# A mixture-of-experts layer on one core: expert rows gated at eviction and added into DRAM by accumulating scatters

## Chip, cores and metric

One NeuronCore of a Trainium2 chip runs the whole layer. The metric is the device time of one execution in microseconds (us), the median of the runs shown.

## What is computed

The kernel is one layer of an encoder trunk: a token mixer, a cross-attention, a mixture of experts and a last RMSNorm, for 512 tokens of 1024 channels in float32. The change concerns the experts and what follows them. A router picks 4 of 32 experts for each token, so 2048 rows go through an expert; each row is weighted by its gate and added to its token.

```python
def moe_ffn(h, w_router, b_router, w1, b1, w2, b2):
    ...
    top_val, top_idx = lax.top_k(logits, TOP_K)        # TOP_K = 4 of 32
    gate = jax.nn.softmax(top_val, axis=-1)
    ...
    def expert_block(args):
        xb, e = args
        hc = xb @ w1[e] + b1[e]                        # 1024 -> 2048
        ...
        return act @ w2[e] + b2[e]                     # 1024 -> 1024
    ...
    y_assign = yrows[row] * sorted_gate[:, None]
    out = jax.ops.segment_sum(y_assign, sorted_tok, num_segments=T)
x = x + moe_ffn(rmsnorm(x, g_moe), ...)
return rmsnorm(x, g_final)
```

## The kernel before

**Stages.** The dense part (projections, attention, retention, cross-attention, router) takes the first 700 us. Then come 32 expert steps, and then a tail that gathers, sums, normalises and stores.

**Expert weights.** Each expert has 12 chunks of 1 MB (8 of w_exp_in, 4 of w_exp_out). SyncE loads all 384 of them in the order of use into 20 slots of SBUF (`load`, L524). A slot is refilled when `w_used` says that TensorE has left it. The first refills wait for `order_ready`: the order of the experts is worked out on VectorE (L1413 to L1436), by their counts of tokens.

**One step p on TensorE** (`step`, `up`, `x_turn`, `index`, `down`, `act_turn`): `up(p)` multiplies the step's rows by w_exp_in (L2001), `x_turn(p+1)` transposes the rows of the next expert (L1959), `index(p+2)` finds the tokens of the one after (L1949, eight bf16 products with the 0/1 table `pick`), `down(p-1)` multiplies by w_exp_out (L2025), `act_turn(p)` transposes the activation (L1969). A step has g = 3 or 2 groups of 32 rows, that is 96 or 64 places, in the rhythm 3, 3, 2. Places that no token fills are computed like the others. The products of an expert run in four column tiles of TensorE, so a result lies in PSUM as 32 partitions for each quarter s of the 1024 channels.

**The other engines in a step.** ScalarE evicts the result of `down` into `y_sb` (`y_evict`, L1030, L1031) and sends all 96 or 64 places to the DRAM tensor `y_main` with four plain DMAs on its own queue (`y_send`, L1037). VectorE forms the activation (`swiglu`), turns the found token numbers into `idx` (`index`, L1410) and makes the next `pick` (`choose`, L1396). GpSimd copies two small selectors and issues the gather of the token rows of a coming expert from `h_rows` (`gather_rows`, L666).

**Tail.** VectorE has worked out for each token in which rows of `y_main` its four expert rows lie (`place_rows`). GpSimd issues sixteen indirect gathers of 128 rows each (`early_row`, L714), once the step before the last has left its weight slots. VectorE multiplies twelve of them by their gates and adds them to the residual `res` (`add_row`, L1618); TensorE does the other four as products with a diagonal matrix of gates (`last_rows`, L2071). The last expert never goes to DRAM: `last_down` (L2049), eviction to `y_last` (L1070) and a product with its gates (`own_rows`, L2065) put its share into PSUM. Then, for each of four tiles of 128 tokens, VectorE adds PSUM to `res` (`add_last`, L1634), ScalarE squares and sums, VectorE scales (L1645), and SyncE stores (L580).

```python
            for u in range(TT * TOPK):
                early_row(u)
...
                if t == TT - 1:
                    dve.wait_ge(last_done, 1)
                else:
                    dve.wait_ge(own_done, t + 1)
                    dve.wait_ge(row_used, TOPK * (t + 1))
```

Of the kernel before, what the change touches and what calls it, by code (L numbers as in the profile page):

```python
# [23 lines left out]
P = 128  # L24
T = 512
# [22 lines left out]
LAST_ROW = BIG * CAP + (SMALL - 1) * LOW  # L48
# [10 lines left out]
ROWS = 8  # L59
# [34 lines left out]
def sorted_place(m, i):  # L94

    return (m * 2 + 2, m * 2 + 3, m + BIG)[i]
# [57 lines left out]
def constant_tables():  # L154
# [26 lines left out]
    tok = np.zeros((P, TT, 2), np.float32)  # L181
    tok[:, :, 0] = P * np.arange(TT)[None, :] - 2 * T
    tok[:, :, 1] = i[:, None]
    return {"c_mats": mats, "c_rot": rot, "c_dec": dec.astype(np.float32), "c_tok": tok.reshape(P, 2 * TT)}


def layer_kernel(nc, x, mem, w_in, w_sb_o, w_ret_o, w_mix_out, w_cq, w_ckv, w_co,
# [7 lines left out]
    y_main = nc.dram_tensor("y_main", [LAST_ROW, D], F32, kind="Internal").ap()  # L195
    y_big, y_small = y_main[0:BIG * CAP, :], y_main[BIG * CAP:LAST_ROW, :]
    y_over = nc.dram_tensor("y_over", [(NC - NE) * CAP, D], F32, kind="Internal").ap()

    with ExitStack() as ctx:
# [14 lines left out]
        spare = sb("spare", [P, 12 * CAP])  # L214
# [89 lines left out]
        for name, n in (("top", 32), ("topi", 32), ("idxf", 16), ("gate", 16), ("gsum", 4), ("grec", 4), ("nmax", 4),  # L304
                        ("rk", 16), ("jj", 16), ("rowf", 16), ("rowi", 16), ("oh", 512), ("sel", 128),
                        ("rank", 128), ("slot", 128), ("cnt", 32), ("slots", TT * NC), ("brt", 32), ("tabi", 32),
                        ("nov", 1), ("tokf", 2 * TT),
                        ("jm", 16), ("gate2", 16), ("rowj", 16), ("key", 32), ("ord", 32), ("base", 32), ("shift", 32),
                        ("apart", 16), ("glast", 4), ("rlast", 4), ("tmpl", 16)):
            names[name] = w_(at, n)  # L310
            at += n
# [7 lines left out]
        rowi, rowj = names["rowi"].bitcast(U32), names["rowj"].bitcast(U32)  # L319
        oh = names["oh"].rearrange("p (t k e) -> p t k e", t=TT, k=TOPK)  # L320
        oh2 = moe[:, 1792:2304].rearrange("p (t k e) -> p t k e", t=TT, k=TOPK)
        sel = names["sel"].rearrange("p (t e) -> p t e", t=TT)
        rank = names["rank"].rearrange("p (t e) -> p t e", t=TT)
# [8 lines left out]
        place_n = moe[:, 3872:3872 + NE]  # L332
# [26 lines left out]
        def held(s):  # L359
# [10 lines left out]
        gate_d = [names["oh"][:, P * k:P * k + P] for k in range(TOPK)]  # L370
        y_rows = [held(down_chunk(n, q) % SLOTS)[:, D * a:D * a + D] for n in (NE - 3, NE - 2) for q in range(W2) for a in range(2)]
# [45 lines left out]
        bias_turn, at_made, at_kept, y_third, y_kept, y_stored, order_ready = (  # L417
            sem(n) for n in ("bias_turn", "at_made", "at_kept", "y_third", "y_kept", "y_stored", "order_ready"))
        row_in = [sem(f"row_in{n}") for n in range(TT * TOPK)]
        row_used, f_last = sem("row_used"), sem("f_last")  # L420
        zero_ready, zero_stored, pool_turn, over_used = (sem(n) for n in ("zero_ready", "zero_stored", "pool_turn", "over_used"))
        last_used, diag_ready = sem("last_used"), sem("diag_ready")
        zero_x = sem("zero_x")
        pickl_ready, gl_made, gl_kept, last_done, own_done = (
            sem(n) for n in ("pickl_ready", "gl_made", "gl_kept", "last_done", "own_done"))
# [85 lines left out]
        def _(sp):  # L511
# [63 lines left out]

            sp.wait_ge(route_done, 2)
# [4 lines left out]
            with sp.If(n > 0):  # L581
                sp.wait_ge(row_used, (TT - 1) * TOPK)
                with sp.Fori(0, OVER) as j:
                    with sp.If(j < n):
                        b = sp.value_load(table[0:1, bass.ds(j, 1)], min_val=0, max_val=OB - 1)
                        sp.wait_ge(w_used, j * EC + (DP + NE * EC))
                        for c in range(EC):
                            load(b % NE, c, c)
                sp.wait_ge(stored[0], 32)
# [11 lines left out]
        def _(pool):  # L601
# [97 lines left out]

            step(0, 0, 1, CYCLE[0])  # L700
            step(1, 1, expert_at(2), CYCLE[1])
            with pool.Fori(0, CYCLES - 1) as m:
                four = [expert_at(m * 3 + (2 + i)) for i in range(4)]
                for i in range(3):
                    step(m * 3 + (2 + i), four[i], four[i + 1], CYCLE[(i + 2) % 3])
            four = [expert_at(NE - 3 + i) for i in range(3)]
            step(NE - 3, four[0], four[1], CYCLE[2])
            pool.wait_ge(sel_used, NE - 1)
            bias_on(four[1], four[2])
            bias_of(sel_last, four[2])  # L710
            pool.wait_ge(w_used, DP + down_chunk(NE - 2, W2))
            pool.wait_ge(y_stored, (NE - 1) * 64)
            def early_row(u):
                pool.indirect_dma_start(out=y_rows[u], out_offset=None, in_=y_main,  # L714
                                        in_offset=bass.IndirectOffsetOnAxis(ap=rowi[:, u:u + 1], axis=0)
                                        ).then_inc(row_in[u], 16)

            for u in range(TT * TOPK):
                early_row(u)
# [4 lines left out]
            with pool.If(n > 0):  # L724
# [3 lines left out]
                nc.gpsimd.memset(xrows, 0.0).then_inc(zero_ready, 1)  # L728
                pool.wait_ge(zero_stored, 16)
# [1449 lines left out]
```

## Time and profile before

| | us |
|---|---|
| median of 3 runs | 1763.63 (1761.3 to 1763.95) |
| profiled execution | 1762.6 |
| its span | 1760.8 |
| TensorE matmuls busy | 1688.6 (96%) |
| VectorE busy | 459.5 (26%) |
| ScalarE busy | 385.3 (22%) |
| GpSimd busy | 111.3 (6%) |

The profiled execution is 1.0 us below the median, and 1.8 us longer than its span. All times inside the program are counted from the start of the span. The page also cuts the span into 40 slices: from the 18th slice (748 us) to the last but one the DMA engines are busy in nine tenths or more, at 386 to 418 GB/s, and TensorE is too. An engine's busy share says nothing of what ends a wait; that is read from the views whose rows stand below.

### The profile page before, as it was taken

The numbers are of one execution on the slowest core, as the hardware profiler recorded it, in microseconds if no ns is written. First come the engines' busy times: TensorE is split into PE (matmuls) and PEld (weight loads), VectorE is DVE, ScalarE is ACT, GpSimd is POOL, SyncE is SP. The second block draws the span as 40 slices with busy tenths as digits, with TensorE's granted clock in tenths as the row PEclk, the third lists the DMA queues.
The fourth block names the chain that finished last, engine by engine and source line by source line (L and its number), as shares of the span: only waits on it lengthen the run. The fifth ranks groups of instructions, "written<-read, shape, count | busy, mean of one in ns | idle before, by whom it ended". The sixth has DMA issues, their size and how long they took to land.

```text
span 1760.8 us, 36114 instructions
## 1 busy us (share of the span) xinstructions
PE 1688.6 (96%) x15618; PEld 943.5 (54%) x15618; DVE 459.5 (26%) x857; ACT 385.3 (22%) x602; POOL 111.3 (6%) x189
## 2 busy tenths in 40 slices
PE   7989999999999998999999999999999999999995
PEld 6766887888888766434434343434343334333341
DVE  4354526424645243551000010101010000010006
ACT  5464323433335333001101010000000000001001
POOL 0011300000000010000000000000000000000004
PEclk9999999999999999899999999999999999999998
DMA  6203531224225425799999999999999999999997
GB/s 243 72 24 80 180 99 40 73 97 166 96 84 204 167 99 218 297 386 394 391 411 399 411 398 411 401 408 409 403 410 400 411 410 404 411 410 402 410 418 285
DMA packets 105505, 503.09 MB, mean 286 GB/s; under 512 B 11190, under 2 KB 21974, under 8 KB 55856
## 3 DMA queue, kind: packets, MB, share of 16 engines
q1 hardware_dynamic: 83920, 461.40, 66.4%
q0 software_dynamic: 8128, 26.37, 4.7%
q10 hardware_dynamic: 13312, 13.12, 2.1%
q8 instruction: 125, 2.05, 0.5%
q14 instruction: 20, 0.16, 0.0%
HBM read 486.25 MB, written 15.20 MB: 285 GB/s over the span
## 4 chain that ended last, share of the span: by engine, by line
PE 73%; DMA 11%; SPq 11%; DVE 2%; issue 1%; ACT 1%; POOL 1%; POOLq 0%; ACTq 0%; DVEq 0%
PE ps L2001 22%; SPq L524 11%; PE ps L1689 10%; PE ps L1690 10%; PE ps L1691 10%; PE ps L2025 10%; DMA ring<-in_w_exp_in 4%; DMA moe<-in_w_exp_in 3%; DMA moe<-in_w_exp_out 2%; DMA work<-in_w_exp_in 2%; PE ps L1785 1%; PE ps L1832 1%; PE ps L1852 1%; PE ps L1992 1%; PE ps L1959 1%
## 5 line engine op out<-in xcount | busy, mean ns | idle before, releaser
L2001 PE MATMUL ps<-ring,moe 128*32 128x512 f32 x3296 | 363.1, 593 | 6.4 <-DMA ring<-in_w_exp_in 6.4
L1584 DVE TENSOR_SCALAR moe<-ps 128x768 f32<-128x768 f32 (+1 forms) x32 | 28.0, 875 | 856.4 <-PE ps L2001 856.4
L2001 PEld LDWEIGHTS ps<-ring,moe 128*32 128x32 f32 x3296 | 98.6, 110 | 254.2 <-issue 218.3
L2025 PE MATMUL ps<-ring,moe 128*32 128x256 f32 x3328 | 184.4, 379 | 0.9 <-DMA ring<-in_w_exp_out 0.9
L1122 DVE TENSOR_TENSOR wl<-raw,wh 128x1024 fp32r<-128x1024 f32 x102 | 123.6, 1224 | 231.5 <-ACT wh L765 231.5
L1689 PE MATMUL ps<-oph,wh 128*128 128x512 f32 x384 | 151.8, 395 | 4.6 <-DVE opl L1157 2.2
L765 ACT ACTIVATE wh<-raw 128x1024 fp32r<-128x1024 f32 x102 | 106.9, 1060 | 224.0 <-PE ps L1691 224.0
L1690 PE MATMUL ps<-opl,wh 128*128 128x512 f32 x384 | 150.5, 392 | 0.0
L1691 PE MATMUL ps<-oph,wl 128*128 128x512 f32 x384 | 150.2, 391 | 0.0
L1017 ACT ACTIVATE moe<-ps 128x768 f32<-128x768 f32 (+1 forms) x32 | 23.8, 744 | 571.7 <-DVE moe L1584 571.7
L2025 PEld LDWEIGHTS ps<-ring,moe 128*32 128x32 f32 x3328 | 99.3, 110 | 76.6 <-DMA ring<-in_w_exp_out 1.9
L2001 PE MATMUL ps<-moe 128*32 128x512 f32 x1120 | 125.3, 592 | 1.5 <-DMA moe<-in_w_exp_in 1.5
L2001 PE MATMUL ps<-work,moe 128*32 128x512 f32 x1088 | 120.9, 593 | 4.7 <-DMA work<-in_w_exp_in 4.6
L1689 PE MATMUL ps<-wh,oph 128*128 128x512 f32 x248 | 97.5, 393 | 0.7 <-ACT work L823 0.7
L1690 PE MATMUL ps<-wl,oph 128*128 128x512 f32 x248 | 96.6, 389 | 0.0
L1691 PE MATMUL ps<-wh,opl 128*128 128x512 f32 x248 | 96.5, 389 | 0.0
L1689 PEld LDWEIGHTS ps<-oph,wh 128*128 128x128 f32 x384 | 72.8, 189 | 21.9 <-issue 6.0
L2001 PEld LDWEIGHTS ps<-moe 128*32 128x32 f32 x1120 | 33.5, 110 | 88.9 <-issue 78.6
L1691 PEld LDWEIGHTS ps<-oph,wl 128*128 128x128 f32 x384 | 72.8, 190 | 15.4
L1690 PEld LDWEIGHTS ps<-opl,wh 128*128 128x128 f32 x384 | 72.8, 190 | 14.6
L2001 PEld LDWEIGHTS ps<-work,moe 128*32 128x32 f32 x1088 | 32.0, 110 | 89.2 <-issue 70.7
L674 POOL CAST sel_c<-work 96x32 bf16 (+1 forms) x64 | 16.9, 290 | 902.9 <-DVE moe L1410 853.2
(325 smaller groups left out, 1770.6 us busy)
## 6 DMA issues: line engine op xcount, KB each, us to landing
ring<-in_w_exp_in SPq DMA_DIRECT2D x152, 1024.0 KB, 28.1
ring<-in_w_exp_out SPq DMA_DIRECT2D x78, 1024.0 KB, 28.6
moe<-in_w_exp_in SPq DMA_DIRECT2D x52, 1024.0 KB, 28.4
work<-in_w_exp_in SPq DMA_DIRECT2D x52, 1024.0 KB, 28.6
moe<-in_w_exp_out SPq DMA_DIRECT2D x26, 1024.0 KB, 28.8
raw<-in_w_in SPq DMA_DIRECT2D x25, 1024.0 KB, 5.5
work<-in_w_exp_out SPq DMA_DIRECT2D x24, 1024.0 KB, 27.1
y_main<-moe ACTq DMA_DIRECT2D x88, 96.0 KB, 9.4
```

The source lines that it names most:

```text
L524: sp.dma_start(held(s), expert_chunk(e, c)).then_inc(w_ring[s], 16)
L765: nc.scalar.activation(half_hi(g), raw[:, c % RAW, g % 2 * PC:(g % 2 + 1) * PC], ACT.Copy).then_inc(w_hi, 1)
L1017: nc.scalar.activation(glu_s[:, 0:g], ps[:, 0:g, 0:256].rearrange("p j (n a) -> p j a n", a=2), ACT.Silu, scale=ALPHA).then_inc(s_ready, 1)
L1122: nc.vector.tensor_tensor(half_lo(g), raw[:, g // 2 % RAW, g % 2 * PC:(g % 2 + 1) * PC], half_hi(g), ALU.subtract).then_inc(w_lo, 1)
L1584: nc.vector.tensor_scalar(act_n[:, 0:g], ps[:, 0:g, 256:512].rearrange("p j (n a) -> p j a n", a=2), 1.0 - LIMIT, 1.0 + LIMIT, ALU.max, AL ...
L1689: nc.tensor.matmul(o, a_hi_, b_hi_, start=start, stop=False)
L1690: nc.tensor.matmul(o, a_hi_, b_lo_, start=False, stop=False)
L1691: return nc.tensor.matmul(o, a_lo_, b_hi_, start=False, stop=stop)
L1785: ins = nc.tensor.matmul(ps[:, 2 * (u % RING) + hh, P * (b - kb):P * (b - kb) + n], neg_from_r if b == kb else neg_ones_r, part, start=Fal ...
L1832: nc.tensor.matmul(ps[:, 4 + kb, 0:n], k_r[r:r + 64, h // 2, kb * P:(kb + 1) * P], q_r[r:r + 64, h // 2, kb * P:T], start=True, stop=True) ...
L2001: ins = nc.tensor.matmul(ps[32 * s:32 * s + 32, j, :], xt[:, k, 32 * j:32 * j + 32], w[:, s, :, :], start=False, stop=(k == KT - 1), tile_ ...
L2025: ins = nc.tensor.matmul(y_bank(s, j), at[:, a, j, q, :], w[:, a, s, :], start=False, stop=(q == W2 - 1 and a == 1), tile_position=(0, 32 ...
```

## The change

**What goes.** `y_main` and the four stores of each step, `place_rows` and the tables behind it, the sixteen gathers at the end, the sums on VectorE and the diagonal products on TensorE.

**What comes.** A DRAM tensor `sums` of 512 rows, seen also as 2048 pieces of 256 channels (`sum_parts`). ScalarE stores the residual into it before the experts (`res_store`, four DMAs of 512 KB). `index` finds beside the token number also the gate of each place (a second column, and the gate cut into three bf16 parts, so twelve products and not eight) and keeps both in `found`. `spread` (TensorE, float32, 4g small products) copies token number and gate of each place to the four partitions that hold its four quarters. `now` (VectorE) makes from them the row of `sum_parts` and the scale. `y_evict` (ScalarE) is now g activations with that scale. `scatter` (GpSimd) issues g indirect DMAs of 128 pieces of 1 KB that add into `sum_parts`; a place without a token gets an index beyond the bound, and nothing is moved for it. At the end SyncE loads `sums` back into `res` (`sums_back`), after the scatters of the first 31 experts have landed. The last expert goes as before through `own_rows`.

**What moves.** The gates are normalised before the first expert instead of beside it. `index(1)` moves from ahead of the first `up` to between its chunks, and `index(0)` comes new in its place; the order of the experts, for which SyncE waits, comes behind it on VectorE.

```diff
+    sums = nc.dram_tensor("sums", [T, D], F32, kind="Internal").ap()
+    sum_parts = sums.rearrange("n (s d) -> (n s) d", s=4)
...
+    tok[:, 2 * TT] = 8 * T + i // 32
...
+            def sums_back():
+                for t in range(TT):
+                    sp.dma_start(res[:, t, :], sums[t * P:(t + 1) * P, :]).then_inc(sums_in[t], 16)
+
+            sp.wait_ge(y_stored, scattered(NE - 1))
+            sums_back()
...
+            def scatter(n, g):
+
+                pool.wait_ge(y_kept, n + 1)
+                pool.sem_inc(bias_turn, 1)
+                for j in range(g):
+                    pool.indirect_dma_start(out=sum_parts, out_offset=bass.IndirectOffsetOnAxis(ap=place_now[:, j:j + 1], axis=0),
+                                            in_=y_sb[:, j, :], in_offset=None, bounds_check=4 * T - 1, oob_is_err=False,
+                                            compute_op=ALU.add).then_inc(y_stored, 16)
...
                 for i in range(3):
-                    step(m * 3 + (2 + i), four[i], four[i + 1], CYCLE[(i + 2) % 3])
...
+                    step(m * 3 + (3 + i), four[i], four[i + 1], CYCLE[i])
+                    scatter(m * 3 + (2 + i), CYCLE[i])
...
-            for u in range(TT * TOPK):
-                early_row(u)
+            scatter(NE - 3, groups(NE - 3))
+            scatter(NE - 2, groups(NE - 2))
...
-            def y_evict(n, g, down_end, stores):
+            def y_evict(g, down_end, now):
+                act.wait_ge(now_ready, now)
                 act.wait_ge(w_used, down_end)
...
+                for j in range(g):
+                    ins = nc.scalar.activation(y_sb[:, j, :], ps[:, 4 + j // 2, j % 2 * 256:j % 2 * 256 + 256], ACT.Copy,
+                                               scale=weight_now[:, j:j + 1])
+                ins.then_inc(y_kept, 1)
...
+            def now(n, g, stores=None):
+                dve.wait_ge(spread_done, n + 1)
+                if stores is not None:
+                    dve.wait_ge(y_stored, stores)
+                spread = ps[:, 3, 8:8 + 2 * g].rearrange("p (j v) -> p j v", v=2)
+                nc.vector.tensor_scalar(place_now[:, 0:g], spread[:, :, 0], 4.0, place_base, ALU.mult, ALU.add)
+                nc.vector.tensor_copy(weight_now[:, 0:g], spread[:, :, 1]).then_inc(now_ready, 1)
...
             def add_last(t):
...
+                dve.wait_ge(own_done, t + 1)
+                dve.wait_ge(sums_in[t], 16)
...
-                    for c in range(2):
-                        ins = nc.tensor.matmul(ps[0:32 * g, 3, 0:1], pick[:, t, 0:32 * g], tok_b[:, t, c:c + 1],
...
+                    for c in range(3):
+                        ins = nc.tensor.matmul(ps[0:32 * g, 3, 0:2], pick[:, t, 0:32 * g], column[:, t, c, :],
...
+            def spread(n, g, r, nows, founds):
+
+                pe.wait_ge(found_out, founds)
+                pe.wait_ge(now_ready, nows)
+                for j in range(g):
+                    for s in range(4):
+                        ins = nc.tensor.matmul(ps[32 * s:32 * s + 32, 3, 8 + 2 * j:10 + 2 * j], ident[0:32 * g, 32 * j:32 * j + 32],
+                                               found[0:32 * g, r, :], start=True, stop=True, tile_position=(0, 32 * s),
+                                               skip_group_check=True)
+                ins.then_inc(spread_done, 1)
...
                 up(p, CYCLE[i], p * 2 + 1)
                 x_turn(p + 1)
+                spread(p - 1, groups(p - 1), (p - 1) % 3, p - 1, p + 2)
                 if to_index:
                     index(p + 2, CYCLE[(i + 2) % 3])
                 down(p - 1, groups(p - 1), p * 2)
```

Two places in the order of the instructions carry the steps of the prediction. The first is TensorE in a step with three groups, between the last chunk of `up` and the first chunk of `down`; before, it transposes rows (L1959), indexes (L1949) and starts the bias of `down` (L2016):

```order
L1959 MATMUL ps<-ident,moe 128x96 [waits at_kept,x_in]
L1959 MATMUL ps<-ident,moe 128x96 x7
L1949 MATMUL ps<-moe 64x1 [waits idx_out,pick_ready]
L1949 MATMUL ps<-moe 64x1 x7
L2016 MATMUL ps<-bias_b,sel_c 32x256 [waits sel_ready,y_kept,at_kept]
L2016 MATMUL ps<-bias_b,sel_c 32x256 x11
```

Now (the lines are those of the changed kernel: L1898 `x_turn`, L1887 `spread`, L1877 `index`, L1957 the bias of `down`):

```order
L1898 MATMUL ps<-ident,moe 128x96 [waits at_kept,x_in]
L1898 MATMUL ps<-ident,moe 128x96 x7
L1887 MATMUL ps<-spare,ident 32x2 [waits now_ready,found_out]
L1887 MATMUL ps<-spare,ident 32x2 x11
L1877 MATMUL ps<-spare,moe 64x2 [waits found_out,pick_ready]
L1877 MATMUL ps<-spare,moe 64x2 x11
L1957 MATMUL ps<-bias_b,sel_c 32x256 [waits sel_ready,y_kept,at_kept]
L1957 MATMUL ps<-bias_b,sel_c 32x256 x11
```

Twelve small float32 products and four more of `index` stand in TensorE's queue in each such step. The second place is the end of GpSimd's program; before, after the selectors of the last expert (L674), it issues the gathers of the tail (L714):

```order
L674 COPY sel_c<-work 96x32 [waits sel_used]
L674 ISA
L674 COPY sel_c<-work 96x32 x2
L714 DMA ring<-y_main,work 128x1024 [waits y_stored,w_used]
L714 DMA ring<-y_main,work 128x1024 x15
L721 DMA work<-in_g_final 128x1024 [waits at_kept]
```

Now (L681 the selectors, L712 `scatter`):

```order
L681 ISA [waits sel_used]
L681 COPY sel_c<-work 96x32
L681 ISA
L681 COPY sel_c<-work 96x32 x2
L712 DMA sums<-moe,spare 2048x256 [waits y_kept]
L712 DMA sums<-moe,spare 2048x256 x2
L712 DMA sums<-moe,spare 2048x256 [waits y_kept]
L712 DMA sums<-moe,spare 2048x256 x2
L734 DMA work<-in_g_final 128x1024 [waits at_kept]
```

The sixteen gathers are gone, and the scatters of the last two experts that use DRAM stand there, each behind the eviction that fills `y_sb`.

## Rows read from the trace of the kernel before

**Rows 1.** Windows of core 0: busy time by engine, clock, DMA share, GB/s

```profile
core 0: us, PE busy (x) PEld busy (x) DVE busy (x) ACT busy (x) POOL busy (x), PEclk, DMA share, GB/s
...
705.00:710.00 5.00, 4.08 (x19) 4.09 (x20) 4.05 (x9) 0.00 (x0) 0.00 (x0) 0.50 0.76 314
710.00:715.00 5.00, 5.00 (x47) 5.00 (x47) 0.00 (x0) 0.00 (x0) 0.00 (x0) 1.00 0.00 0
...
1200.00:1300.00 100.00, 100.00 (x1320) 41.53 (x1312) 8.53 (x15) 9.63 (x16) 6.18 (x12) 1.00 1.02 405
...
1500.00:1600.00 100.00, 95.04 (x1172) 36.90 (x1168) 6.96 (x12) 8.67 (x14) 4.57 (x9) 1.00 1.02 408
```

**Rows 2.** Timeline, TensorE: first product of every third step (start us, us)

```profile
845.40 0.61 PE L1992 MATMUL ps<-bias_b,sel_c 96*32 96x512 bf16 x8
936.86 0.61 PE L1992 MATMUL ps<-bias_b,sel_c 96*32 96x512 bf16 x8
...
1302.71 0.62 PE L1992 MATMUL ps<-bias_b,sel_c 96*32 96x512 bf16 x8
...
1493.93 0.62 PE L1992 MATMUL ps<-bias_b,sel_c 96*32 96x512 bf16 x8
1591.29 0.61 PE L1992 MATMUL ps<-bias_b,sel_c 96*32 96x512 bf16 x8
```

**Rows 3.** Waits of TensorE, 760 to 1720 us: us in total, times, longest

```profile
PEld ps L2001 <- DMA ring<-in_w_exp_in: 30.7, 41, 1.9
```

**Rows 4.** Page, DMA queues: packets, MB, share of 16 engines' span

```profile
q0 software_dynamic: 8128, 26.37, 4.7%
q10 hardware_dynamic: 13312, 13.12, 2.1%
```

**Rows 5.** DMA issues: count, KB each, median us from issue to landing

```profile
y_main<-moe ACTq DMA_DIRECT2D x88, 96.0 KB, 9.4
y_main<-moe ACTq DMA_DIRECT2D x36, 64.0 KB, 7.9
...
work<-in_c_dec POOLq DMA_DIRECT2D x8, 128.0 KB, 2.4
```

**Rows 6.** Timeline, all engines, 715 to 725 us

```profile
715.60 0.15 DVE L1410 TENSOR_SCALAR moe<-ps 96x1 uint32<-96x1 f32 x1 [6.41 <-PE ps L1949]
...
724.31 0.96 SPq L524 DMA_DIRECT2D ring<-in_w_exp_in  x2
```

**Rows 7.** Timeline, TensorE: weight loads and products of small tiles

```profile
716.59 0.34 PEld L2001 LDWEIGHTS ps<-ring,moe 128*32 128x32 f32 x8
...
1384.46 0.48 PE L1949 MATMUL ps<-moe 128*96 128x1 bf16 x8
...
1384.87 0.51 PE L2016 MATMUL ps<-bias_b,sel_c 96*32 96x256 bf16 x12
```

**Rows 8.** Timeline, all engines, 1703 us to the end

```profile
1703.22 0.59 ACT L1031 ACTIVATE moe<-ps 128x512 f32<-128x512 f32 x1
...
1718.57 0.97 POOL L714 DMA_INDIRECT ring<-y_main,work  x1 [40.48 <-PE ps L2001]
...
1727.83 1.92 PE L2049 MATMUL ps<-moe 128*32 128x512 f32 x16 [0.25 <-DMA moe<-in_w_exp_out]
...
1729.88 0.60 ACT L1070 ACTIVATE moe<-ps 128x512 f32<-128x512 f32 x1 [7.91 <-PE ps L2049]
1730.53 3.70 PE L2065 MATMUL ps<-moe,spare 64*128 64x512 f32 x16 [0.78 <-ACT moe L1070]
...
1742.90 9.47 PE L2071 MATMUL ps<-ring,work 128*128 128x512 f32 x16 [8.66 <-DMA ring<-y_main,work]
...
1744.71 1.06 ACT L1085 ACTIVATE moe<-work 128x1024 f32<-128x1024 f32 x1 [12.75 <-DVE work L1634]
...
1752.41 1.23 DVE L1634 TENSOR_TENSOR work<-ps,work 128x1024 f32<-128x1024 f32 x1 [1.45 <-PE ps L2071]
...
1755.98 1.28 DVE L1645 SCALAR_TENSOR_TENSOR work<-work,small 128x1024 f32<-128x1024 f32 x1 [0.27 <-ACT small L1088]
```

More of the change, by code:

```diff
@@ L58 @@
 AHEAD = 5
-ROWS = 8
 W1 = KT
@@ L91, in groups, with scattered @@
     return GR if p < 2 else CYCLE[(p - 2) % 3]
-def sorted_place(m, i):
-    return (m * 2 + 2, m * 2 + 3, m + BIG)[i]
+def scattered(n):
+    return 16 * sum(groups(k) for k in range(n))
 def up_chunk(n, c):
@@ L997, in _, with res_store @@
             act.preload_act_table_set("natural_log_exp_and_others")
+            def res_store():
+                for t in range(TT):
+                    act.dma_start(sums[t * P:(t + 1) * P, :], res[:, t, :]).then_inc(res_stored, 16)
+            res_store()
             act.wait_ge(route_done, 1)
@@ new lines, in _, with gates_of, choose_with, index @@
+            chain(nc.vector.tensor_tensor(gate_parts[:, :, 2, :], left, gate_parts[:, :, 1, :], ALU.subtract))
+            chain.wait()
+            def gates_of(e):
+                nc.vector.tensor_copy(column[:, :, :, 1], gate_parts[:, :, :, bass.ds(e, 1)].rearrange("p t g o -> p t (g o)"))
+            def choose_with(c, e, g, table=None):
+                gates_of(e)
+                choose(c, g, table)
+            choose_with(0, 0, groups(0))
+            def index(n, g, r, first=False):
+                dve.wait_ge(idx_done, n + 1)
+                if not first:
+                    nc.vector.tensor_scalar(idx[0:32 * g, :], ps[0:32 * g, 3, 0:1], float(2 * T), None, ALU.add).then_inc(idx_out, 1)
+                nc.vector.tensor_copy(found[0:32 * g, r, :], ps[0:32 * g, 3, 0:2]).then_inc(found_out, 1)
@@ L1421, in _ @@
             chain(nc.vector.tensor_reduce(place, larger, AX.X, ALU.add))
-            index(1, groups(1))
+            index(0, groups(0), 0, first=True)
+            choose_with(1, 1, groups(1))
             chain.wait()
@@ L1550, in overflow @@
+            index(1, groups(1), 1)
+            third = expert_at(2)
+            choose_with(third, third, CYCLE[0])
             def overflow():
@@ L1591, in _ @@
             dve.wait_ge(x_in, 16)
-            index(2, CYCLE[0])
-            choose(expert_at(3), CYCLE[1])
+            index(2, CYCLE[0], 2)
+            fourth = expert_at(3)
+            choose_with(fourth, fourth, CYCLE[1])
             overflow()
@@ L1981, in chunk_in, with up @@
                 return held(c)
-            def up(n, g, sel, first=False, over=None):
+            def up(n, g, sel, first=False, over=None, between={}):
                 pe.wait_ge(xt_kept, n + 1)
@@ L2095, in _ @@
             pe.wait_ge(b_hi, 3)
-            index(1, groups(1), first=True)
-            up(0, groups(0), 1, first=True)
+            index(0, groups(0))
+            up(0, groups(0), 1, first=True, between={1: lambda: index(1, groups(1))})
             x_turn(1, first=True)
@@ L2102, in _ @@
             x_turn(2)
+            spread(0, groups(0), 0, 0, 3)
             index(3, CYCLE[1])
```

341 lines of the change are left out of this document (104 added, 237 removed).

## Prediction, made before the changed kernel ran

> **What bounds the kernel now.** First the windows: from 1200 us on, the DMA engines are at a share of 1.02 and 405 to 408 GB/s in every window, while TensorE's busy time falls from 100.0 of 100 us to 95.0 [rows 1]. So the expert part has two resources near their limit, and the timeline tells which one sets the pace. A cycle of three steps (3, 3, 2 groups) takes 91.46 us from 845.40 to 936.86, and three of them still take 274.4 to 1302.71 (1302.71 less 936.86 is 365.85, four cycles of 91.46). The last full cycle takes 97.36 us, 1493.93 to 1591.29 [rows 2]. 91.46 us is TensorE's own pace; the longer cycles wait for weights, as the waits view says [rows 3]. The weights that landed ahead are used up by about 1300 us, so the DMA engines, full all the time, set when the last product ends. Of waiting there are 14.2 us in the three cycles from 1302.71 to 1591.29 (288.6 less 274.4), and at 5.9 a cycle some 8 us more to the end, 22 us together. Without any wait for weights the last product, which ends at 1729.75 (1727.83 + 1.92 [rows 8]), would end near 1708. That is TensorE's slack. The tail is read from the end of the timeline: sixteen gathers from 1718.57 on, the diagonal products that wait for them until 1742.90, the last addition to the residual at 1752.41, the end at 1760.8 [rows 8].
>
> **The tail, −13.2 us.** Sums, additions on VectorE and the diagonal products go. The last expert's share stays: eviction at 1729.88 for 0.60, then its products, 3.70 us for four tiles, 0.92 each, from 1730.53 [rows 8]. The first tile could be added at 1731.6. VectorE's path to its fourth addition is then three additions of 1.23, two scalings of 1.28, two short pairs of operations of 0.35 and, once, a wait of about 0.7 for the square (1.06) and root on ScalarE; 1731.6 + 3.7 + 2.6 + 0.7 + 0.7 = 1739.3. Before, the fourth addition started at 1752.41 [rows 8]. From there on both go the same way, so 13.2 us are saved, if the sums are back in time. For that the scatter of the 31st expert must land before some 1720 and SyncE's four loads (2 MB, 5 us at 408 GB/s) just behind the last weights. Its result is evicted at 1703.8, 26 us before the last product ends; with 4 us to issue it and the 9.4 us of a store [rows 5] it lands by 1717.2, some 12 us ahead of that product's end [rows 8].
>
> **The DMA engines in the expert part, +17.8 us.** Removed: `y_main`'s stores, 88 × 96 KB and 36 × 64 KB [rows 5], 11.0 of the 13.12 MB of the ScalarE queue. That queue took 2.1% of 1760.8, 37.0 us of all engines [rows 4]; the stores' part is 31.0. They carry 2688 rows, of which many are empty places. Added: the scatters carry only rows with a token, 2048 less the last expert's (at most 64), taken as 2000. At the price of a plain store they would take 31.0 × 2000/2688 = 23.1 us. But each KB added into DRAM is also read there first, and no row shows an accumulating DMA. Lower bound: as a plain store, 23.1, so −7.9 in all; below that nothing speaks for it, since the same bytes are written. Upper bound: read, read and write one after the other, three times, 69.3, so +38.3. The nearest row for reading rows from DRAM is the GpSimd queue, mostly gathers: 4.7% of 1760.8 is 82.8 us for 26.37 MB, 3.14 us a MB [rows 4]. 2000 rows are 8.2 MB: 25.7 us. Store plus read, 48.8, is what I take: 48.8 − 31.0 = +17.8. As the engines are full, this moves the last weight and with it the last product.
> The Trainium skill (Collectives: The Full Stack, "The bandwidth ceiling: the fold count and why AG ≠ RS ≠ AR") says that an add in the DMA path costs no cycles of its own, but two source reads on one read ring, and so halves the rate. By that rule the scatters would cost twice a plain store, 46.2, and the term would be +15.2; no run here shows it yet.
> `res_store` is 2 MB more near 700 us; the engines stand at a share of 0.76 and then 0.00 from 705 to 715 us [rows 1], so it costs nothing. Without that gap it would be 5 us. The loads of `sums_back` stand behind the last weights on their queue.
>
> **The start, +1.2 us.** SyncE's refills begin at 724.31, behind the order of the experts that VectorE works out after L1410 at 715.60 [rows 6]. VectorE now waits for four products more (4 × 0.06) and does a copy, the gates' copy and a `choose` ahead of it: about 1 us. The gates' own normalising (some 4 us) fits into the 6.41 us that VectorE idled before L1410.
>
> **TensorE, 0 while the DMA engines cover it.** `index` grows by four products: eight take 0.48, so +0.24 in each of 30 steps, 7 us. `spread` is 12 or 8 float32 products, each of which the trace counts twice, as with L2001: 24 or 16 pairs of load and product. Price of a pair: 43 ns by the float32 loads (0.34 for 8) and by the bias products (0.51 for 12), 60 ns by `index` (0.48 for 8) [rows 7]. With 21 steps of three groups and 10 of two that is 664 pairs, 29 to 40 us; if the four column tiles overlap fully, a quarter of the dearer price, 10 us. So TensorE gets 17 to 47 us more, 36 taken. Its last product would then end without any wait at 1708 + 36 = 1744, and at 1749 by the DMA engines (1729.75 + 17.8 + 1.2). The DMA engines end last, by 5 us. If they did not, TensorE would give +14.
>
> **The new waits.** `now` makes VectorE wait for the scatter of the step before; behind it stand the next `swiglu` and `index`. The scatter is issued at the end of one `down` and needed at the end of the next, about 31 us later; with 4 us to issue and 8 to 15 to land it never holds. GpSimd's `scatter` waits for the eviction; behind it stands the next gather, whose index comes an `up` later. ScalarE loses four DMA issues a step and gains one short activation: nothing.
>
> **Sum.** −13.2 + 17.8 + 1.2 = +5.8 on the profiled 1762.6: 1768.4. The median of the runs stands 1.0 above: **1769 us**.
>
> **The rivals.** *Cheap adds.* An accumulating KB costs no more than a stored one, below about 60 ns where the store takes 46 (37.0 us × 16 engines / 13312 packets, 44 [rows 4]). For it: reads and writes of an engine may run side by side. Then TensorE decides. With its 36 us the result is +14 − 13.2, about 1765; with the low 17 it ends at 1725, 5 us earlier than before, and the whole is −18, **1746**, faster. It decides at about 35 us of added TensorE work. *Dear adds.* Three passes one after another: −13.2 + 38.3 + 1.2 = +26, 1789, or 1790 by the median. For it: pieces of 1 KB, two thirds of them reads and writes of DRAM. *Adds one by one.* Each engine waits for the round trip of an add before it starts the next. 2000 × 4 pieces over 31 experts and 16 engines are 16 in a row; at the 2.4 us of a short lone copy from issue to landing [rows 5] that is 39 us, plus 5 to issue and evict, against a step of 31 to 32. The eviction waits, and 29 steps of some 12 us more give about 2100. The weights flow on meanwhile, so it shows only above 27 us of landing.
> On this the Trainium skill (DMA: Bandwidth & Descriptors, "Two DMAs through the same engine are not ordered") reports that adds to one row directly behind each other read stale data, and with five packets between them no longer; they overlap, then, which speaks against this rival. No run here shows it.
> *The tail is not saved.* The last scatter or the loads back come late, and the additions wait as they did for the gathers: up to +13 more, 1782.
>
> **Chances.** Forecast 0.41 (its own range 1762 to 1777); cheap adds 0.25 (half at 1746 to 1759, half near 1765); dear adds 0.23; one by one 0.06; late tail 0.05. The range 1752 to 1792 leaves out the lowest of the cheap adds, the one by one and the dearest of the dear. A measurement of this kernel can tell 0.2%, 3.5 us, from no change. Faster: 0.13 of the cheap adds, 0.03 of their upper half, and 0.08 of the forecast if its price is nearer to the store: 0.24. The same: 0.09 and 0.11 of these two, 0.20. Slower: the rest of the forecast, 0.22, and 0.23, 0.06, 0.05: 0.56.
>
> **What would show it.** The GpSimd queue's share of the engines less the gathers gives the price of an add: 48.8 us right, under 25 or near 70 a rival. Cycles of three steps: late ones near 99 us if the DMA engines bound, about 95 throughout if TensorE does. 24 instructions of `spread` in 1.0 to 1.4 us. Fourth addition 9 to 10 us behind the last product, where it was 22.7. Wrong would be an eviction of `y_sb` that waits for VectorE's `now`, or landings over 27 us.

## The result and the profile after

The changed kernel takes **1765.25 us** (median of 13 runs, 1763.22 to 1769.24), the kernel before 1762.89 us on the same chip (13 runs, 1760.82 to 1763.95). The ratio is 1.0021, 95% interval 1.0014 to 1.0028. By the ratio the changed kernel is 3.7 us slower, by the medians 2.4 us; the prediction had named 3.5 us as the least that can be told from no change. The forecast was 1769 us, range 1752 to 1792. The profiled execution took 1763.84 us, its span 1762.0, 1.2 us more than before; what follows accounts for this pair of executions.

The page's DMA queues, columns as in [rows 4]:

```profile
q1 hardware_dynamic: 84496, 463.50, 66.6%
q0 software_dynamic: 17920, 26.22, 6.5%
q10 hardware_dynamic: 1152, 4.19, 0.6%
```

GpSimd's queue (q0) went from 4.7% to 6.5%, although the sixteen gathers at the end are gone; the stores of ScalarE's queue (q10) are gone, and what is left of it are `h_rows` and `res_store`. The single packets of the trace show it sharper: 8036 pieces of 1 KB (all but 16 of them added by the scatters) at 101.7 ns, together 51.1 us of each of the 16 engines, and 1.7 us for the places that are skipped. The 10752 stored pieces before took 46.3 ns, together 31.1 us.

TensorE's step starts, as in [rows 2] (start us, us):

```profile
846.63 0.62 PE L1931 MATMUL ps<-bias_b,sel_c 96*32 96x512 bf16 x8
939.68 0.61 PE L1931 MATMUL ps<-bias_b,sel_c 96*32 96x512 bf16 x8
...
1311.85 0.61 PE L1931 MATMUL ps<-bias_b,sel_c 96*32 96x512 bf16 x8
1409.47 0.61 PE L1931 MATMUL ps<-bias_b,sel_c 96*32 96x512 bf16 x8
1509.60 0.61 PE L1931 MATMUL ps<-bias_b,sel_c 96*32 96x512 bf16 x8
1607.35 0.61 PE L1931 MATMUL ps<-bias_b,sel_c 96*32 96x512 bf16 x8
```

A cycle of three steps takes 93.05 us while weights are ahead, where it took 91.46; from 1312 us on the cycles are 97.6, 100.1 and 97.8 us, where the late ones took 97.4. So the picture is the old one: TensorE's own pace first, the pace of the weights later.

The end, all engines (idle time before, and what ended it, in brackets):

```profile
1706.48 1.57 POOL L712 DMA_INDIRECT sums<-moe,spare  x1 [11.87 <-ACT moe L1037]
...
1722.18 0.22 DVE L1438 TENSOR_SCALAR spare<-ps,work 128x3 uint32<-128x3 f32 x1 [26.56 <-DMA sums<-moe,spare]
1722.50 1.20 ACT L1037 ACTIVATE moe<-ps,spare 128x256 f32<-128x256 f32 x3 [15.70 <-DVE spare L1439]
1724.54 1.55 POOL L712 DMA_INDIRECT sums<-moe,spare  x1 [12.78 <-ACT moe L1037]
...
1738.70 1.95 SPq L578 DMA_DIRECT2D work<-sums  x4
...
1742.88 1.92 PE L1990 MATMUL ps<-moe 128*32 128x512 f32 x16 [1.00 <-DMA moe<-in_w_exp_out]
1744.93 0.60 ACT L1064 ACTIVATE moe<-ps 128x512 f32<-128x512 f32 x1 [8.66 <-PE ps L1990]
1745.58 3.70 PE L2006 MATMUL ps<-moe,spare 64*128 64x512 f32 x16 [0.78 <-ACT moe L1064]
1746.75 2.36 DVE L1570 TENSOR_TENSOR work<-ps,work 128x1024 f32<-128x1024 f32 x2 [11.83 <-PE ps L2006]
...
1753.61 1.22 DVE L1570 TENSOR_TENSOR work<-ps,work 128x1024 f32<-128x1024 f32 x1
...
1757.17 1.29 DVE L1581 SCALAR_TENSOR_TENSOR work<-work,small 128x1024 f32<-128x1024 f32 x1 [0.27 <-ACT small L1082]
```

The last product (`last_down`, L1990) ends at 1744.80 instead of 1729.75 [rows 8], 15.05 us later, and it waits for the last weights, as before. Behind it the tail is short: the fourth addition (L1570) starts 8.8 us after it (22.7 before), the end comes 17.2 us after it (31.05 before). So 13.85 us are saved in the tail and 15.05 lost ahead of it. That is the whole difference of the two profiles: **the gain was given back by the DMA engines**.

The loss can be taken apart, because the trace has for every load sixteen landings (the moments at which a part of it is reported as arrived). They are read here as one for each of the 16 DMA engines. Those of the last weight load (us of the span, worked out from the trace's landing events):

```
                 first    mean     last    last - first
before           1717.0   1721.1   1727.8   10.8
after            1721.6   1733.4   1742.8   21.2
```

The mean says how much work all engines had, the last one when TensorE may go on. The mean moved by 12.3 us, and the engines drifted further apart, which adds 2.7 us (last less mean: 6.7 before, 9.4 after). The windows show the same thing from outside, with the last weight still out:

```profile
core 0: us, PE busy (x) PEld busy (x) DVE busy (x) ACT busy (x) POOL busy (x), PEclk, DMA share, GB/s
...
705.00:710.00 5.00, 3.83 (x18) 3.83 (x19) 4.66 (x17) 1.96 (x7) 0.00 (x0) 0.50 1.02 427
710.00:715.00 5.00, 5.00 (x45) 5.00 (x44) 2.80 (x6) 0.00 (x0) 0.00 (x0) 0.95 0.86 347
...
1715.00:1720.00 5.00, 5.00 (x76) 2.05 (x72) 0.00 (x0) 0.00 (x0) 0.00 (x0) 1.00 1.05 394
...
1725.00:1730.00 5.00, 4.90 (x44) 1.02 (x36) 0.00 (x0) 0.00 (x0) 4.20 (x3) 1.00 0.87 335
1730.00:1735.00 5.00, 1.96 (x19) 0.44 (x17) 1.39 (x2) 0.60 (x1) 0.00 (x0) 1.00 0.67 220
```

From 1725 on some engines have nothing left to do while others still owe weights. The first two lines answer to [rows 1]: `res_store` filled the gap of 0.76 and 0.00.

### The profile page after: what moved, and what is told of

Its sections match the earlier page's. It is cut to its first block, busy times and chain, and to the rows that moved or that the text cites. A ratio compares the mean times of both kernels' runs of the same rounds, so it can differ in the third digit from the quotient of the medians.

```text
span 1762.0 us, 37732 instructions
## 1 busy us (share of the span) xinstructions
PE 1694.8 (96%) x16410; PEld 954.5 (54%) x16410; DVE 439.5 (25%) x917; ACT 391.6 (22%) x632; POOL 225.6 (13%) x257
## 3 DMA queue, kind: packets, MB, share of 16 engines
q0 software_dynamic: 17920, 26.22, 6.5%
## 4 chain that ended last, share of the span: by engine, by line
PE 78%; DMA 11%; SPq 6%; DVE 2%; ACT 1%; issue 1%; ACTq 0%; POOL 0%; DVEq 0%
PE ps L1940 25%; PE ps L1966 11%; PE ps L1618 10%; PE ps L1620 10%; PE ps L1619 10%; SPq L524 6%; DMA ring<-in_w_exp_in 4%; DMA work<-in_w_exp_in 3%; DMA moe<-in_w_exp_in 2%; DMA moe<-in_w_exp_out 2%; PE ps L1714 1%; PE ps L1761 1%; PE ps L1898 1%; PE ps L1781 1%; PE ps L1931 1%; PE ps L1908 1%
## 5 line engine op out<-in xcount | busy, mean ns | idle before, releaser
L1940 PEld LDWEIGHTS ps<-ring,moe 128*32 128x32 f32 x3296 | 98.9, 110 | 256.7 <-issue 225.0
L712 POOL DMA_INDIRECT sums<-moe,spare x84 | 131.1, 1560 | 285.1 <-ACT moe L1037 234.5
L1037 ACT ACTIVATE moe<-ps,spare 128x256 f32<-128x256 f32 x84 | 34.0, 471 | 288.3 <-PE ps L1966 272.6
L681 POOL CAST sel_c<-work 96x32 bf16 (+1 forms) x64 | 17.1, 294 | 528.9 <-DVE moe L1430 492.8
```

What stands on the lines that cost most here:

```text
L712: pool.indirect_dma_start(out=sum_parts, out_offset=bass.IndirectOffsetOnAxis(ap=place_now[:, j:j + 1], axis=0), in_=y_sb[:, j, :], in_off ...
L1037: ins = nc.scalar.activation(y_sb[:, j, :], ps[:, 4 + j // 2, j % 2 * 256:j % 2 * 256 + 256], ACT.Copy, scale=weight_now[:, j:j + 1])
L1940: ins = nc.tensor.matmul(ps[32 * s:32 * s + 32, j, :], xt[:, k, 32 * j:32 * j + 32], w[:, s, :, :], start=False, stop=(k == KT - 1), tile_ ...
```

## Experiments

Two questions were open: what an added piece costs the DMA engines, and whether the end is set by their total work or by the slowest of them. A third is whether the new waits matter. Each kernel ran against the kernel before; ratios are to it.

### Price of the adds: without adding, without data, half the data

```diff
 after_plain:
-                                            in_=y_sb[:, j, :], in_offset=None, bounds_check=4 * T - 1, oob_is_err=False,
-                                            compute_op=ALU.add).then_inc(y_stored, 16)
+                                            in_=y_sb[:, j, :], in_offset=None, bounds_check=4 * T - 1, oob_is_err=False).then_inc(y_stored, 16)
 after_none:
-                                            in_=y_sb[:, j, :], in_offset=None, bounds_check=4 * T - 1, oob_is_err=False,
+                                            in_=y_sb[:, j, :], in_offset=None, bounds_check=0, oob_is_err=False,
 after_half:
-    sum_parts = sums.rearrange("n (s d) -> (n s) d", s=4)
+    sum_parts = sums.rearrange("n (s d) -> (n s) d", s=8)
...
-                                            in_=y_sb[:, j, :], in_offset=None, bounds_check=4 * T - 1, oob_is_err=False,
+                                            in_=y_sb[:, j, 0:128], in_offset=None, bounds_check=4 * T - 1, oob_is_err=False,
```

> The scatters write without adding (left out: the addition; the rows of sums are overwritten). Theory: the price is the read and add of each piece, 102 ns a KB against 46 ns of a stored one; 8036 pieces times 56 ns over 16 engines are 28 us of DMA work less. Then TensorE decides: last product at 1722 to 1728, time 1743 to 1750. Rival: the price is that of scattered pieces of 1 KB, whether added or not; 1763 to 1767, pieces at 95 to 105 ns.

> The bound of the scatters is 0, so that nearly every piece is skipped (left out: the experts' shares of all but one piece, the last expert's excepted); spread, index, now and every issue stay. This shows what TensorE's added work is worth alone: with 17 us of it (0.55 a step) the last product ends at 1722 to 1728 and cycles stay at 93.05 throughout, time 1743 to 1748; with the 36 us that I had predicted 1744 and 1762. If the weights alone already end later, 1735 or more and late cycles over 95.

> Each added piece is 512 B instead of 1 KB, as many pieces as before (left out: half of each expert row; the other half is added at wrong places). If the price is by the byte: pieces at 50 to 60 ns, some 22 us of DMA work less, 1743 to 1749. If it is by the piece: still 90 to 102 ns, 1760 to 1766, and larger pieces would be the way to a faster kernel.

Measured: `after_plain` 1742.76 us, ratio 0.9887 (0.9872 to 0.9902); `after_none` 1741.67 us, 0.9885 (0.9870 to 0.9900); `after_half` 1746.18 us, 0.9914 (0.9899 to 0.9928). `after_none`, step starts and last product:

```profile
1311.97 0.62 PE L1931 MATMUL ps<-bias_b,sel_c 96*32 96x512 bf16 x8
...
1591.10 0.62 PE L1931 MATMUL ps<-bias_b,sel_c 96*32 96x512 bf16 x8
...
1717.06 3.61 PE L1990 MATMUL ps<-moe 128*32 128x512 f32 x32
```

The three cycles from 1311.97 to 1591.10 take 93.04 us each, nothing is waited for, and the last product ends at 1720.67. That is TensorE's own end with all of `spread`, `index` and `now` in place; in the changed kernel the DMA engines end 24 us later. GpSimd's queue on the pages of `after_plain` and `after_half`, with the scatter's row of the former:

```profile
q0 software_dynamic: 9856, 26.21, 4.7%
...
L712 POOL DMA_INDIRECT sums<-moe,spare x84 | 82.8, 985 | 283.4 <-ACT moe L1036 246.0
```

```profile
q0 software_dynamic: 17920, 22.11, 5.5%
```

The same bytes, written without adding, take 4.7% of 1741.6 us, 81.9 us, where the adds take 114.5 (6.5% of 1762.0): 32.6 us are the price of adding, not of scattering. Without the add neighbouring pieces also travel joined (see the end), but that is not what does it: the 200 packets of `after_plain` that hold a single piece (1036 B with three skipped places) took 47.2 ns, where an added piece takes 101.7. The price of an add goes mostly by the byte: an added 512 B takes 64.4 ns, an added 1 KB 101.7 ns, that is, by these two sizes, 27 ns for the piece and 37 for each 512 B. So all three runs put the price on the add. Not every number was met: the times of `after_plain` and `after_none` lie 0.2 and 1.3 us under their ranges, and an added 512 B took 64.4 ns, not 50 to 60. TensorE's pace (1720.67) is what a cheap add would have uncovered.

### Price of the adds: each store, each add twice

```diff
 before_twice:
-                rows = dst.rearrange("(c j t) (s d) -> c s t j d", c=tiles, t=32, s=4)
-                for s in range(4):
+                for to in (dst, copies[dst.shape[0]]):
+                    rows = to.rearrange("(c j t) (s d) -> c s t j d", c=tiles, t=32, s=4)
+                    for s in range(4):
...
 after_twice:
-                for j in range(g):
-                    pool.indirect_dma_start(out=sum_parts, out_offset=bass.IndirectOffsetOnAxis(ap=place_now[:, j:j + 1], axis=0),
+                for to, j in itertools.product((sums, again), range(g)):
+                    pool.indirect_dma_start(out=to.rearrange("n (s d) -> (n s) d", s=4), out_offset=bass.IndirectOffsetOnAxis(ap=place_now[:, j:j + 1], axis=0),
...
-                for t in range(TT):
-                    act.dma_start(sums[t * P:(t + 1) * P, :], res[:, t, :]).then_inc(res_stored, 16)
+                for to, t in itertools.product((sums, again), range(TT)):
+                    act.dma_start(to[t * P:(t + 1) * P, :], res[:, t, :]).then_inc(res_stored, 16)
```

(The waits on the counts of stores and adds are doubled with them.)

> The kernel before with each store of y_main done a second time into a copy in DRAM, 10752 pieces more. By the packets' own time (46.3 ns each) that is 31.1 us more for every engine: last product 31 us later, 1790 to 1796. If a store costs the engines more than its packets show (the price that the change took away would then be more than the 31.0 us of the prediction): over 1798. If stores run partly beside the reads of the weights: under 1788.

> The changed kernel with each scatter done a second time, onto a second copy of the residual in DRAM (2 MB more are stored for it near 700 us, up to 5 us of the engines). The doubled stores put the mean of the last load's landings from 1721.1 to 1742.5, with a start 1.5 us earlier: 22.9 us for 31.1 us of packets, 0.74 of their time. Theory: an added piece too costs the engines about that share of its packet; the scatters' 52.8 us of packets cost 34 (22.9 for the stores they replace, and 11.2 that the landings' mean moved beyond the later start) to 39, so the mean goes from 1733.4 to 1767 to 1777, time 1797 to 1810. Rival A: the full 52.8, mean at 1786 to 1791, time 1815 or more. Rival B: adds to DRAM wait for each other, and twelve in a row hold `now` back: landings over 25 us and steps that wait for them from 900 us on, time over 1830.

Measured: `before_twice` 1794.88 us, ratio 1.0185 (1.0170 to 1.0201); `after_twice` 1821.34 us, 1.0337 (1.0320 to 1.0355). Step starts of the two where weights set the pace:

```profile
1309.40 0.61 PE L1994 MATMUL ps<-bias_b,sel_c 96*32 96x512 bf16 x8
...
1609.79 0.61 PE L1994 MATMUL ps<-bias_b,sel_c 96*32 96x512 bf16 x8
```

```profile
1234.39 0.62 PE L1931 MATMUL ps<-bias_b,sel_c 96*32 96x512 bf16 x8
...
1651.61 0.62 PE L1931 MATMUL ps<-bias_b,sel_c 96*32 96x512 bf16 x8
```

Three cycles in 300.4 us, four in 417.2: 100.1 and 104.3 us a cycle. Once more storing costs 2.7 us a cycle (100.1 less 97.4), once more adding 5.4 (104.3 less 98.9, the mean of the changed kernel's last two). An add costs the engines about twice a store, by this measure and by the packets (101.7 to 46.3 ns, 2.2). `before_twice` hit its time (1790 to 1796) by luck:

```profile
1748.68 3.61 PE L2051 MATMUL ps<-moe 128*32 128x512 f32 x32
1774.38 10.00 PE L2073 MATMUL ps<-ring,work 128*128 128x512 f32 x16 [17.59 <-DMA ring<-y_main,work]
```

Its last product ended at 1752.29, 22.5 us later than before and not 31; the other 9.5 of the 32 us by which its profile is longer came in the tail, where the diagonal products waited 17.59 us for their gathers instead of 8.66.

By the landings of the last load the second stores moved the mean by 21.4 us, and 22.9 with the earlier start; the second adds moved it by 48.3 (to 1781.7), of which up to 7 belong to a later start and the second copy of the residual. The mean lies between theory and rival A. The scatters of the two sets landed in 9.6 and 13.2 us (medians), so rival B (over 25) is out. The whole time, 1821.34, falls into rival A's range, because the last scatter's eviction and landing came late: SyncE's loads were issued at 1797.67, behind the last product (1793.69).

What doesn't close: by these prices replacing the stores by the adds should have moved the mean by 18 to 27 us, and it moved by 11.2 beyond the later start (the late cycles by 1.5 each, some 15 in ten). The kernel before had begun some of its sixteen gathers [rows 8] while its last weights were still landing, but that is not the reason: its sixteenth load from the end landed on average at 1681.2, and the changed kernel's at 1693.8. They were 12.6 us apart already, 37 us ahead of the first gather (1718.57). `after_none` gives a price for the first set of adds: the mean of its last load is 1702.4, 31.0 us ahead of the changed kernel's, with the DMA engines full as well (share 1.02 up to 1690 us). Its refills began 2.8 us earlier, and its 10748 skipped places take 4.8 us more of packets, so the first adds cost 28 to 36 us, where the second ones cost 41 to 48. The stores of the kernel before come out at 17 to 25 us in the same way, near the second stores' 21.4 to 22.9. So it is the first adds that cost less than their doubling says; why stays open.

### Which engine does the work

A place c = 32 j + t of a step is gathered by DMA engine c // (2g), if the gather's rows are dealt out in sixteen equal runs; its four pieces go out from partitions 32 s + t. The table of places (`constant_tables`) fills eight of the sixteen runs first. The trace has no engine numbers, so this was tested by its effect on the sixteen landings.

```diff
 after_even, before_even:
-        order = [c for e in FULL for c in free.pop(e)]
...
+            c = min((c for c in range(32 * g) if c not in order),
+                    key=lambda c: (sum(load.get(k, 0) for k in keys(c, n)), c))
 after_opt:
+            load += SLOW / 1900
...
+                tries[c][c // n] += 0.16
+                tries[c][[c % 32 // 4, c % 32 // 4 + 8]] += 0.204
+            order.append(min(sorted(tries), key=lambda c: round(tries[c].var(), 9)))
 after_tab:
-        mats[10 - g, :, order] = np.arange(32 * g)[:, None]
+        mats[10 - g, :, PLACES[g]] = np.arange(32 * g)[:, None]
```

> Places filled evenly over the sixteen gather groups and over t // 4, t // 8 and t % 16; nothing else changes. Theory: the slowest of the sixteen DMA engines sets the end; in the trace after the change the sixteen landings of the last weight load lie 21.2 us apart (10.7 before), the last one 9.4 us behind their mean. Even places bring them within 10 us and the last product from 1744.8 to 1736 to 1740; time 1757 to 1762. Rival A: the sum of the DMA work sets the end, the landings close up but the last one stays: 1764 to 1766. Rival B: the uneven table makes up for another uneven load that is still there; without it the landings lie over 25 us apart: 1769 or more.

> The same even places in the kernel before, where they reach the gathers alone. If the uneven table itself was the uneven load there too: the landings of the last load go from 10.7 us apart to under 7, time 1757 to 1761. If it makes up for an uneven load of something else (the stores of y_main or the weights): landings 18 us apart or more, time 1767 to 1775. The second is what I expect, since the table is written out by hand.

> The place table is filled by a sum kept for sixteen engines: 0.16 us for a gathered row on engine c // (2 g), 0.204 us for its four added pieces on each of the engines t // 4 and t // 4 + 8, and a head start of 12 to 20 us over the run for the eight engines that the hand-written table spares. Worked out with the same sum, the engines of the changed kernel lie 21.2 us apart (its landings: 21.2), those of this table 7.0, the last 2.9 behind the mean. Theory (the slowest engine sets the end): mean of the last load's landings stays at 1733 to 1734, the last one at 1737 to 1738.5 instead of 1742.8, last product at 1738.5 to 1741, time 1758 to 1761. Rival A (which engine does the work doesn't matter): 1764 to 1767. Rival B (the chain over the last scatter and the loads of sums takes over): last product as in the theory, but first addition over 4 us behind it, 1761 to 1765.

> The first table took too little for the eight spared engines and too much for a gathered row: its landings lay 14.4 us apart, where the sum had said 7.0. A fit of the sum to the landings of five runs gives 16 to 22 us more over the run for engines 5, 6 and 9 to 14, 0.125 us for a gathered row, 0.184 us for its added pieces on each of two engines (the residue is 0.6 us). The table here is searched by that sum: engines 3.9 us apart, the last 1.1 behind the mean. Theory: mean of the last load's landings at 1733 to 1734 in a profile whose expert part starts as in the changed kernel, the last one at 1734.5 to 1737, last product 1737 to 1739.5, 3 to 5 us less than with the first table: 1758 to 1761. Rival: the sum doesn't carry over, the landings stay 13 us or more apart and the time at 1763 to 1765. Rival: the chain over the last scatter holds the first addition back, 1761 to 1763.

Landings of the last load as above, first `up` of the first full cycle (in the two kernels of the table above 845.40 and 846.63), median and ratio:

```
                 first    mean     last   last - first  first up  us        ratio
before_even      1710.1   1719.4   1730.4   20.3         844.43   1765.08   1.0017 (1.0008 to 1.0026)
after_even       1723.6   1733.4   1744.0   20.4         847.85   1766.08   1.0024 (1.0014 to 1.0034)
after_opt        1730.1   1736.2   1744.5   14.4         849.94   1763.49   1.0008 (1.0000 to 1.0017)
after_tab        1729.5   1735.1   1742.7   13.2         847.91   1764.65   1.0018 (1.0009 to 1.0028)
```

`before_even` came out as expected in its landings (18 us or more apart), though its time is 2 us under the 1767 to 1775 that went with them: with the gathers dealt out evenly, eight landings lie at 1710.1 to 1713.8 and eight at 1724.0 to 1730.4, so, in this reading, eight engines have some 15 us more of something else to do, and the written table makes up for it. The same bytes end 2.6 us later at the last landing, and the kernel is about 3 us slower: the slowest engine counts, not the sum. `after_even` missed: it closed nothing. Its landings have the same two halves, and rival B was nearest in kind, though at 20.4 and not over 25 us; its time, 1766.08, is rival A's, whose landings should have closed. The two searched tables close the landings from 21.2 to 14.4 and 13.2 us, but mostly at the early end: the last one, set against the first `up`, comes 1.6 and 1.4 us earlier, not 4 to 8. The sum by which they were searched (7.0 and 3.9 us) doesn't carry over, and both times (1763.49 and 1764.65) missed the 1758 to 1761 expected. So unevenness is a part of the 15.05 us, 2.7 by the table of the result, and the tables won back about half of that at the last landing; what loads the eight engines, and how to even out the last 13 us, stays open.

### The new wait at the end

```diff
 after_end:
+                if after is not None:
+                    pool.wait_ge(y_stored, after)
...
-            scatter(NE - 2, groups(NE - 2))
+            scatter(NE - 2, groups(NE - 2), place_end, y_end, scattered(NE - 2))
...
-            now(NE - 2, groups(NE - 2), scattered(NE - 2))
+            now(NE - 2, groups(NE - 2), None, place_end, weight_end)
 after_opt_end, after_tab_end: the same, with the tables of after_opt and after_tab
```

> Only the last scattered expert gets its own places, weights and row buffer, so that its eviction no longer waits 15.7 us for the scatter before it; GpSimd waits for that instead, ahead of the issue. Theory: that wait cost nothing, since in the changed kernel the first addition waited for TensorE's own rows and not for the sums; the scatter is issued 1 to 3 us earlier and the time stays, 1763 to 1767. Rival: the chain of the last scatter sets the end, 2 us less.

> Both together. If the end of the table's kernel is set by the last product: the same time as with the table alone, within 1 us. If it is set by the chain over the last scatter: 2 to 3 us less than with the table alone, 1756 to 1759.

> The searched table together with the last scattered expert's own places, weights and row buffer. If the chain over the last scatter holds the first addition back with the table alone: 1 to 3 us less than that, 1756 to 1760. If not, the same time as with the table alone.

Measured: `after_end` 1767.44 us, ratio 1.0028 (1.0018 to 1.0037); `after_opt_end` 1763.76 us, 1.0015 (1.0006 to 1.0024); `after_tab_end` 1763.61 us, 1.0001 (0.9991 to 1.0011). The end of `after_end`:

```profile
1717.54 1.20 ACT L1042 ACTIVATE moe<-ps,spare 128x256 f32<-128x256 f32 x3 [10.57 <-PE ps L1971]
1723.20 1.55 POOL L717 DMA_INDIRECT sums<-moe,spare  x1 [11.28 <-DMA sums<-moe,spare]
...
1737.53 2.27 SPq L581 DMA_DIRECT2D work<-sums  x4
```

The eviction goes 5 us earlier, the scatter 1.3 (1723.20 for 1724.54), the loads back 1.2. Of that 1.0 us is the earlier start of this profile (first `up` at 845.65 for 846.63). The last product ended at 1745.76, 1.0 us later, and the time doesn't fall (it lies 0.4 us above the expected 1763 to 1767): the wait of 15.70 us cost nothing, since the first addition waited for TensorE (L2006 in the profile after), not for the sums. With the tables the intervals with and without this edit overlap, so nothing is shown there. By its ratio `after_tab_end` is the best of the versions that leave nothing out, level with the kernel before; none beats it.

## Why the prediction was right, step by step

The result lies 3.8 us below the forecast, in its own narrower range, on the line between the same and slower.

- **The tail, −13.2.** Measured −13.85, and the fourth addition 8.8 us behind the last product, where 9 to 10 were named. The sums were in time, but less early than worked out: the 31st expert was evicted at 1722.50, where 1703.8 had been taken, and the loads back were issued at 1738.70, 6 us ahead of the last product's end.
- **The DMA engines, +17.8.** The mechanism was right; the size of this term was off. By packets the scatters take 51.1 and 1.7 us, where 48.8 was taken, and the stores 31.1, where 31.0 was taken: 21.7 us more. But the landings moved by 11.2 in the mean beyond the later start, 13.9 with the engines' drift (last product +15.05 less the start's 1.1). Packet times on one queue are no plain sum on the engines: the second set of stores cost 22.9 of its 31.0 us. The prediction took them as a plain sum, so a price 4 us too low (48.8 for 52.8) and an effect counted in full made up for each other in part; that is luck.
- **The Trainium skill's rule** (Collectives: The Full Stack, "The bandwidth ceiling: the fold count and why AG ≠ RS ≠ AR"), two source reads on one ring for each add, gave twice a store and +15.2. The trace agrees: 2.2 by packet, 2.0 by cycle, and the term came out at 13.9, nearer to the rule's than to mine.
- **The start, +1.2.** Measured +1.1; SyncE's first refill against [rows 6]:

```profile
725.40 0.96 SPq L524 DMA_DIRECT2D ring<-in_w_exp_in  x2
```

- **TensorE, 36 taken, 17 to 47.** Too dear, and it didn't show because it was covered. `spread` and the longer `index`:

```profile
1396.94 0.37 PE L1887 MATMUL ps<-spare,ident 96*32 96x2 f32 x24
1397.24 0.70 PE L1877 MATMUL ps<-spare,moe 128*96 128x2 bf16 x12
```

  24 pairs of load and product in 0.37 us, 15 ns a pair, where 43 to 60 was taken, and 1.0 to 1.4 us in all were named (the trace has 672 pairs, 22 steps of three groups and 9 of two, where 664 were counted); `index` grew by 0.22 (0.48 in [rows 7]). A cycle grew by 1.6 us, 16 us in 30 steps, a little under the lower bound. TensorE alone would end at 1720.67 (`after_none`), not at 1744, so the cover was 24 us and not 5.
- **`now`** was said never to hold. It held once, at the last scattered expert, for 15.70 us: behind the last `up` chunks there is no step of 31 us between the scatter and the next `now`. That is the sign that the prediction named as wrong; `after_end` shows that it cost nothing.
- **The rivals.** Cheap adds were excluded by 101.7 ns (the limit was about 60), dear adds by 51.1 us (69.3), adds one by one by the landing of 10.0 us (over 27 needed), the late tail by the first addition. `after_plain` is the cheap-adds rival made real: 1742.76, where its low case was 1746.

```profile
sums<-moe,spare POOLq DMA_INDIRECT x84, 10.0
```

## What to carry over

Work that is moved from an idle tail into a stretch that the DMA engines fill is not hidden there: price it in engine time. An add into DRAM took about twice a store of the same bytes here, in packet time (2.2) and in the doubled runs (2.0); of the swap's 21.7 us of packets 13.9 reached the last product. When a load sets the end, read its sixteen landings: the mean tells the work, the last less the mean what better dealing could give back. A wait that looks long at the end is worth nothing until the instruction that ends last waits for it.

## What the runs showed that was not expected

- An add into DRAM costs GpSimd more too: 1560 ns for an issue of 128 pieces, 985 without the add (the same row of the two pages), and 1560 also in `after_none`, where all but a few pieces are skipped. Without the add four neighbouring pieces are recorded as one packet of up to 4 KB (9856 packets on the queue); with it each stands alone (17920).

```profile
L712 POOL DMA_INDIRECT sums<-moe,spare x84 | 131.1, 1560 | 285.1 <-ACT moe L1037 234.5
```

- In the profile of `after_opt` the whole expert part began 3.3 us later. The granted clock was 0.83 in 740 to 760 us, where the changed kernel had 1.00 behind the same idle time of 1.68 us ahead of the transposes, which took 1.54 instead of 0.87 us. The windows of the two, after first:

```profile
740.00:760.00 20.00, 18.22 (x175) 6.17 (x178) 15.56 (x27) 2.08 (x3) 1.60 (x3) 1.00 1.01 396
```

```profile
740.00:760.00 20.00, 18.32 (x154) 5.81 (x156) 15.67 (x28) 2.32 (x3) 1.70 (x3) 0.83 0.95 369
```

  So TensorE ran a part of that stretch at 1.2 instead of 2.4 GHz, and such a stretch moves the first steps of one execution by as much as the whole change moves the time. The kernel before had 0.91 there.
